# Second feed-forward of a two-block transformer: where the two turned strips are made, and the place of one copy between ScalarE's copies of them

**Profile.** One profiled execution on the slowest core, in us unless ns is written; L12 is line 12 of the kernel. 1 busy time (PEld: TensorE's weight loads), 2 busy tenths in 40 slices (PEclk: granted clock), 3 DMA queues, 4 the chain that ended last, 5 costly groups with the idle time before them and its releaser, 6 DMA issues.

```text
span 2475.1 us, 28978 instructions
## 1 busy us (share of the span) xinstructions
PE 2439.9 (99%) x11187; PEld 2014.6 (81%) x11187; DVE 1804.6 (73%) x2292; ACT 1371.5 (55%) x1726; POOL 49.5 (2%) x96
## 2 busy tenths in 40 slices
PE   9999999999999999999999999999999999999998
PEld 7888888888888888888888778878887887888887
DVE  6455545655698988889777687565788998988854
ACT  6446555445555555556545555564666666667543
POOL 1000110000000000000003000000000000000000
PEclk9999999999999999999999999999999999999999
DMA  7655545665666666656666455555565665666664
GB/s 232 193 173 159 174 153 162 195 195 190 195 196 205 193 200 200 196 186 209 199 200 208 138 152 161 162 182 183 178 195 171 192 190 179 188 188 190 211 206 157
DMA packets 239587, 460.11 MB, mean 186 GB/s; under 512 B 16614, under 2 KB 18832, under 8 KB 239072
## 3 DMA queue, kind: packets, MB, share of 16 engines
q1 hardware_dynamic: 237744, 452.65, 59.4%
q0 software_dynamic: 1680, 5.69, 0.8%
q10 hardware_dynamic: 32, 0.01, 0.0%
HBM read 456.19 MB, written 2.10 MB: 185 GB/s over the span
## 4 chain that ended last, share of the span: by engine, by line
PE 92%; DVE 4%; ACT 3%; issue 1%; DMA 1%; DVEq 0%; POOL 0%; SPq 0%; ACTq 0%; POOLq 0%
PE acc L686 13%; PE acc L688 13%; PE acc L687 13%; PE acc L987 12%; PE acc L989 12%; PE acc L988 12%; PE mis L987 2%; PE mis L988 2%; PE mis L989 2%; PE acc L706 1%; PE acc L705 1%; PE acc L707 1%; PE mis L659 1%; PE mis L1251 1%; PE mis L784 1%
## 5 line engine op out<-in xcount | busy, mean ns | idle before, releaser
L1566 ACT ACTIVATE wf<-wf_raw 128x1024 fp32r<-128x1024 f32 x452 | 471.7, 1057 | 474.7 <-DVE wf_raw L2349 193.1
L1992 DVE TENSOR_TENSOR lo<-raw,hi 128x1024 fp32r<-128x1024 f32 (+1 forms) x405 | 487.0, 1218 | 334.7 <-ACT hi L1306 331.8
L2361 DVE TENSOR_TENSOR wf<-wf_raw,wf 128x1024 fp32r<-128x1024 f32 x452 | 534.4, 1221 | 57.2 <-ACT wf L1566 54.3
L1306 ACT ACTIVATE hi<-raw 128x1024 fp32r<-128x1024 f32 (+1 forms) x405 | 417.3, 1051 | 267.2 <-PE acc L688 207.7
L987 PE MATMUL acc<-wf,xb_hi 128*128 128x512 f32 x874 | 344.5, 394 | 7.1 <-DVE dsum L2400 6.0
L989 PE MATMUL acc<-wf,xb_lo 128*128 128x512 f32 x874 | 340.9, 390 | 0.0
L988 PE MATMUL acc<-wf,xb_hi 128*128 128x512 f32 x874 | 340.6, 390 | 0.0
L686 PE MATMUL acc<-hi,xa_hi 128*128 128x512 f32 (+1 forms) x704 | 275.2, 391 | 3.9 <-DVE lo L1992 2.3
L688 PE MATMUL acc<-hi,xa_lo 128*128 128x512 f32 (+1 forms) x704 | 272.0, 386 | 0.0
L687 PE MATMUL acc<-lo,xa_hi 128*128 128x512 f32 (+1 forms) x704 | 271.8, 386 | 0.0
L686 PE MATMUL acc<-hi,xb_hi 128*128 128x512 f32 x608 | 242.7, 399 | 4.3 <-DVE lo L1992 4.3
(11 more groups left out here) (480 smaller groups left out, 3681.5 us busy)
## 6 DMA issues: line engine op xcount, KB each, us to landing
raw<-in_w_in SPq DMA_DIRECT2D x216, 512.0 KB, 4.2
wf_raw<-in_w_ffn_in SPq DMA_DIRECT2D x160, 512.0 KB, 3.8
wf_raw<-in_w_down SPq DMA_DIRECT2D x88, 512.0 KB, 4.0
wf_raw<-in_w_gate SPq DMA_DIRECT2D x80, 512.0 KB, 3.8
wf_raw<-in_w_up SPq DMA_DIRECT2D x80, 512.0 KB, 4.2
wf_raw<-in_w_ffn_out SPq DMA_DIRECT2D x44, 512.0 KB, 3.8
raw<-in_w_ffn_out SPq DMA_DIRECT2D x44, 512.0 KB, 4.7
raw<-in_w_out SPq DMA_DIRECT2D x32, 512.0 KB, 4.6
```

The lines of the kernel that those rows point to most:

```text
L1306: nc.scalar.activation(hi[:, slot, :, 0:width], raw[:, slot, :, 0:width], ACT.Copy)\
L1566: nc.scalar.activation(wf[:, f_slot[c], 0, :, :], wf_raw[:, f_slot[c], 1, :, :], ACT.Copy)\
L1992: V.tensor_tensor(lo[:, slot, :, 0:width], raw[:, slot, :, 0:width], hi[:, slot, :, 0:width].bitcast(F32), ALU.subtract).then_inc(lo_ready, 1)
L2361: V.tensor_tensor(wf[:, f_slot[c], 1, :, :], wf_raw[:, f_slot[c], 1, :, :], wf[:, f_slot[c], 0, :, :].bitcast(F32), ALU.subtract).then_inc ...
```

**Starting point.**

- median of three runs: 2475.91 us
- the profiled execution: its own time, its span: 2476.84 us, 2475.1 us
- busy: PE, DVE, ACT: 2439.9 us (99%), 1804.6 us (73%), 1371.5 us (55%)
- share of the chain that ended last: PE, DVE, ACT: 92%, 4%, 3%
- mean granted TensorE clock: 0.999 of full speed
- 1800 to 2240 us (second feed-forward): PE, DVE, ACT busy of 440.00 us: 430.12, 389.26, 278.25 us
- one handover between pairs: chunk (7, 0) starts, ends on PE: 1860.54 us, 1863.36 us
- the same handover: Strassen products start on q5, c11, c12: 1868.74, 1871.08, 1872.27 us

**Reference program.**

```python
D_FF_2 = 5632
def conv_ffn(h, w_ffn_in, conv_w, conv_b, w_ffn_out):
    S = h.shape[1]
    up = h @ w_ffn_in                       # 256x2048 @ 2048x11264
    a, b = up[..., :D_FF_2], up[..., D_FF_2:]
    a_pad = jnp.pad(a, ((0, 0), (CONV_W - 1, 0), (0, 0)))
    a = (conv_w[0] * a_pad[:, 0:S] + conv_w[1] * a_pad[:, 1:S + 1]
         + conv_w[2] * a_pad[:, 2:S + 2] + conv_b)
    return (jax.nn.gelu(a, approximate=True) * b) @ w_ffn_out
```

**Modification.** The `a` strip is no longer turned before chunk (7, 0). Both strips are turned between chunks (7, 0) and (7, 1), one right behind the other. On ScalarE the copies of the two turned strips are made separate, and the hi of the next pair's block sums stands between them instead of behind both. At the last pair, where no block sums follow, and at the last strips (step k = 4 of the down projection) the two copies keep their places.

```diff
-            def turn_b(p):
+            def turn_both(p):
                 pe.wait_ge(y_ok, p.no + 1)
+                turn_half(p.i - 1, 0)
                 turn_half(p.i - 1, 1)
...
                 for k in range(p.nk):
                     between = None
                     if p.wide and k == p.nk - 1:
-                        pe.wait_ge(x_ok, p.no + 1)
-                        turn_half(p.i - 1, 0)
-                        between = turn_b
+                        between = turn_both
...
-            def ab_copy(m):
-                act.wait_ge(a_turned, m + 1)
-                for src, dst, done, ready in ((mis[0], a_sb, a_in, a_turned), (mis[1], b_sb, b_in, b_turned)):
-                    act.wait_ge(ready, m + 1)
-                    act.wait_ge(ff_out, FT + m)
-                    for half in range(2):
-                        last = nc.scalar.activation(dst[:, 2 * half:2 * half + 2, :], src[:, 2 * half:2 * half + 2, :],
-                                                    ACT.Copy)
-                    last.then_inc(done, 1)
+            def turned_copy(m, pair):
+                act.wait_ge((a_turned, b_turned)[pair], m + 1)
+                act.wait_ge(ff_out, FT + m)
+                for half in range(2):
+                    last = nc.scalar.activation((a_sb, b_sb)[pair][:, 2 * half:2 * half + 2, :],
+                                                mis[pair][:, 2 * half:2 * half + 2, :], ACT.Copy)
+                last.then_inc((a_in, b_in)[pair], 1)
...
                 f_hi_of(after, 0, 0)
                 f_hi_of(after, 0, 1)
-                ab_copy(p.i - 1)
+                turned_copy(p.i - 1, 0)
                 if 0 in after.forms:
                     t_hi_of(after, 0)
+                turned_copy(p.i - 1, 1)
                 f_hi_of(after, 1, 0)
                 f_hi_of(after, 1, 1)
                 f_hi_of(after, 2, 0)
...
                 if k == 4:
-                    ab_copy(FT - 1)
+                    turned_copy(FT - 1, 0)
+                    turned_copy(FT - 1, 1)
```

**Effect.** The kernel needs nearly the same time, 0.23% less.

| | before | after |
|---|---|---|
| median of 10 runs | 2476.72 us (2475.72 to 2477.83) | 2471.23 us (2469.59 to 2472.78) |
| ratio, 95% interval | | 0.9977 [0.9967, 0.9987] |
| profiled execution: its own time, its span | 2476.84, 2475.1 us | 2472.78, 2471.1 us |
| one handover to the next, second feed-forward | 45.30 us | 44.66 us |

The kernel is 5.5 us faster, 0.2%. The period of a handover is taken from the starts of the `finish_up` sums on VectorE, nine of them eight periods apart: (2188.04 - 1825.64) / 8 before, (2184.01 - 1826.75) / 8 after. Nine handovers at 0.64 us less make 5.8 us.

What follows compares the result with a forecast made beforehand. TensorE was taken to bound the stage, waiting for VectorE at nine handovers. Nine gains of 0.63 us (5.7 us) and about 0.1 us at the last pair gave 2470.2 us, range 2468.2 to 2472.8.

Steps and rivals of the forecast that it cites:

- the hi of the sums would start 0.86 us earlier: ScalarE, each handover: hi of the block sums, waiting for the first copy only, starts at 1864.55 instead of 1865.41.
- the new limit would be the hi of chunk (1, 0) behind the second copy: ScalarE: hi of chunk (1, 0) starts at 1866.9 against 1866.79, its lo on VectorE about 1868.0 against 1868.61.
- the accumulators would be free 0.63 us earlier: VectorE's finishing sums, and TensorE's last wait, come 0.6 us earlier, not 0.88; nine handovers give 9 x 0.63 = 5.7 us.
- the wait for the block sums would vanish and its time go into the wait for the accumulators: TensorE at the handovers: the block-sum wait disappears, its time moves into the accumulator wait, which stays.
- the 0.1 us for the last pair's handover: The last pair's handover, beside the nine between pairs, was to gain about 0.1 us.
- The way to slower that was named: ScalarE's hi copies 0.1 us later; if they held VectorE or loads, gain lost, 9 x 0.1 us paid, 2476.8 us.

**Why the prediction was right in its sum and in its limit, and where two smaller steps were off.**

**The main cause.** At each of nine handovers from one pair of strips to the next, TensorE needs results that VectorE makes in a fixed order: lo (the rest after rounding) of the next pair's block sums, lo of weight chunk (1, 0), then the sums that free the accumulators. This sequence starts with ScalarE's hi (the rounded copy) of the block sums. Its input was complete at 1860.75 us of one handover (the first row below), but in ScalarE's program it stood behind the copies of both turned strips, the first of which ended at 1861.96 (the second row), and ran at 1865.41. The change puts it behind the first copy only. With this reordering alone, and the turns left in their old places, the kernel took 2459.72 us against 2477.37 before, and TensorE had no wait left in the stage. With the turns moved alone it took 2477.51 us, no change. The order on ScalarE is the whole gain; the moved turns take most of it back.

```profile
1860.06 0.69 DVE L2354 TENSOR_TENSOR tf_raw<-tf_raw,wf_raw 128x512 f32<-128x512 f32 x1
1860.87 1.09 ACT L1875 ACTIVATE a_sb<-mis 128x512 f32<-128x512 f32 x2 [0.89 <-PE mis L1251]
```

| ScalarE's order | turns | handover period | nine, against before | TensorE's waits in the stage |
|---|---|---|---|---|
| old | old | 45.30 us | | 10.0 us |
| old | moved | 45.38 us | +0.7 us | 11.2 us |
| new | moved (the change) | 44.66 us | -5.8 us | 7.3 us |
| new | old | 43.33 us | -17.7 us | none |

**Why moving the turns costs.** With the first turn ahead of chunk (7, 0), as before the change, its copy starts about 1.1 us after the handover begins, and ScalarE is then idle for 2.5 us until the second strip is turned: the hi of the sums (1.4 us) fits in. With both turns behind chunk (7, 0), the first copy starts only after that chunk's twelve matmuls, 2.7 us later, and the hi of the sums with it (4.76 us after the handover begins, against 2.05 with the order changed alone). The sums that free the accumulators start 9.34 us after the handover begins, against 7.93, and TensorE waits again: a period of 44.66 us against 43.33. In the old order the moved turns cost next to nothing, since there the hi of the sums stood behind the second strip's copy in any case. Joining the turns saves TensorE next to nothing: from the end of the pair's step 6, through step 7 and both turns, to the first product of the next pair it needs 7.26 us before and 7.23 after.

**Step by step.** The prediction said that the hi of the sums would start 0.86 us earlier, that the new limit would be the hi of chunk (1, 0) behind the second copy, and that the accumulators would be free 0.63 us earlier. Measured: counted from the start of the handover, the hi of the sums starts 0.90 us earlier (5.66 us before, 4.76 after), and the period fell by 0.64 us. The limit is shown as well: with the hi of chunk (1, 0) put ahead of the second copy, VectorE's 0.16 us pause vanished and the period fell by 0.24 us more. The forecast was nine times 0.63 us, 0.1 us for the last pair and 2470.2 us in all (its own starts give 0.61 us, and its terms add up to 5.8 us and 2470.1), and stands against 2471.23 us measured; the difference of the medians is 5.5 us against 5.7 forecast, and most of the rest is that the kernel before itself measured 0.8 us higher in ten runs than in the three it was forecast from.

One step held only in part: the wait for the block sums would vanish and its time go into the wait for the accumulators. It vanished (2.0 us before, no row after), but the wait for the first accumulator did not grow: it went from 6.0 to 5.3 us. TensorE started the first product of the block sums 0.40 us earlier in the handover, ran it and the next one without the slow start that follows a wait, and the records of the two end 0.56 us earlier (1870.42 - 1859.75 = 10.67 us before, 1870.98 - 1860.87 = 10.11 after). The product that needs the first accumulator started 0.65 us earlier. So the wait took up 0.56 us and lost 0.65, 0.09 us less in each of nine handovers. The forecast time went by the end of VectorE's chain and did not use this step.

The other step is the 0.1 us for the last pair's handover, which did not show: from the ninth handover's sums to the end of the span there are 287.06 us before (2475.1 - 2188.04) and 287.09 after (2471.1 - 2184.01).

The way to slower that was named, ScalarE's later weight copies 0.1 us behind the second strip's copy holding VectorE, is real in sign: the hi of chunk (1, 0) starts 7.04 us after the handover begins before the change and 7.09 after it, and VectorE pauses for it. But it cost only 0.24 us of each handover: before the change it was the lo of the block sums that came late, and its start moved from 7.18 to 6.28 us.

**What was not seen.** The prediction costed the change as a whole, as one shift of the chain. It never asked what each half is worth with the other left out. The numbers for it stood in the trace of before: the first copy ended at 1861.96, the second began at 1864.44, and the hi of the sums takes 1.4 us. The forecast time is right for the pair of edits, and it does not see that one of them takes 11.9 us from the 17.7 that the other is worth.

The Trainium skill, in "PSUM — Partial Sum Buffer", section "Engine vs sequencer instructions", calls the queues of ScalarE and VectorE strict FIFO. The trace agrees: the hi of the sums waited 4.7 us with its input complete, 2.5 us of them with ScalarE idle between the copies.

**What to carry to other kernels.**

When an engine with time to spare (ScalarE was busy 278 of 440 us here) stands on the path, look at what is at the head of its queue in its idle gap, and whether something behind it is ready: filling that gap was worth 17.7 us and no work was taken away. Test the halves of a change by themselves before keeping both; here one half cost 12 us of what the other gave (17.7 us alone, 5.8 us together). Here the next limit stood close behind the first: the hi of the sums came 0.90 us earlier and the handover became 0.64 us shorter. So work out the second arrival (here the hi of the next chunk), not only the first.

The Trainium skill, in "Perfetto Trace Analysis", section "Optimization Strategy", says that a gap which repeats on the engine that should be full can mean too little SBUF or PSUM for the next tile. Here a gap repeated nine times, and a changed order with the same buffers removed it.

**What the runs showed of the hardware.**

- A matmul behind a wait starts its stream slowly: its record is 0.50 us instead of 0.39, and the three matmuls of one product take 0.80 to 0.82 us instead of 0.68. A wait's own figure is also short by 0.16 us, since it is counted from the end of a 0.39 us record and the next start would have come after 0.23. A wait of 0.22 us thus costs about 0.5 us, an estimate from these figures. With 0.3 us added to each of 27 waits, 10.0 us of waits make 18.1 us, and 17.7 were won when all of them went.
- Behind eight transposes the next matmul is followed after 0.31 us instead of 0.23. Joining two groups of eight into one of sixteen did not make the stretch measurably shorter (7.26 and 7.23 us).
- In code that none of the kernels touches, the first feed-forward, a single wait of 1.8 to 2.0 us for VectorE is in the traces of two of the five kernels (the changed one and the one with the order alone) and not in the others. One execution's span is therefore uncertain by about 2 us here, and the periods of the handovers, equal within 0.1 us inside a trace, are the sharper measure. In both traces the chain of work leads back from it to a weight load (`wf_raw<-in_w_up`, 5.17 and 4.99 us, ended at 986.5 and 986.3 us) and 2.30 and 2.34 us for which the profile names no cause ahead of VectorE's next block sum; before the change VectorE started the same sum at 986.53 us without a pause. Why it paused there stays open.
